# Two output chunks of the second attention loaded in other buffers, and the splits of output and up chunks one place further on

### What does this kernel compute?

```python
def swa_sink_mixer(x, w_in, sinks, t5_table, w_out):
    ...
    q, k, v = jnp.split(x @ w_in, [D_MODEL, D_MODEL + kvw], axis=-1)
    ...
    logits = jnp.einsum('bnikgd,bnjkd->bnkgij', q, kb).astype(jnp.float32)
    ...
    probs = jax.nn.softmax(jnp.concatenate([logits, sink], axis=-1), axis=-1)[..., :-1]
    o = jnp.einsum('bnkgij,bnjkd->bnikgd', probs.astype(vb.dtype), vb).reshape(B, S, D_MODEL)
    return o @ w_out

def reference(...):
    ...
        x = layer_norm(alpha * x + h, ln_mix_g[i], ln_mix_b[i])
        x = layer_norm(alpha * x + sq_relu_mlp(x, mlp_w1[i], mlp_w2[i]), ln_ffn_g[i], ln_ffn_b[i])
        gate = jax.nn.sigmoid(x @ ple_w_gate[i])
        x = x + gate * (p[i] @ ple_w_proj[i])
```

### What does the change do?

The list of more raw buffers gets another order, and its first two (raw_heads and the third of the window) are opened once the first half of the gate of layer 0 is full on TensorE; the other eight are opened two chunks later, under the old condition. Output chunks 4 and 5 go into the first two. On ScalarE and VectorE the splits of output chunks 4 to 7 and of the first up chunks move one place further ahead, and the split that VectorE made between the two statistics of the norm is gone.

```diff
@@ -65,6 +65,7 @@
 W_MORE = 6
 RAW_SLOTS = 5
 RAW_MORE = 10
+RAW_EARLY = 2
 RAW_SMALL = 3
 RAW_PARTS = range(3, 8)
 RAW_WIDE = 4
@@ -366,7 +367,7 @@
         xw = window_room("xw", 0, [P, KT, 2, WIN], F32R)
         xn = window_room("xn", 0, [P, KT, WIN])
         wh_window, wl_window, wh_split = (window_room(f"w_window{i}", i * CHW, [P, CHW], F32R) for i in range(3))
-        raw_more = [window_room(f"raw_window{i}", i * CHW, [P, CHW]) for i in range(KT * 2 * WIN // CHW)]
+        raw_windows = [window_room(f"raw_window{i}", i * CHW, [P, CHW]) for i in range(KT * 2 * WIN // CHW)]
         residual_room = region(KT * WIN)
         xres = residual_room("xres", 0, [P, KT, WIN])
         half_room = region(LO_SLOTS * WIN)
@@ -408,7 +409,7 @@
         queries = region(KT * WIN)
         qr = queries("qr", 0, [P, KT, WIN])
         xp = queries("xp", 0, [P, KT, WIN])
-        raw_more += [queries("raw_queries", 0, [P, CHW])]
+        raw_queries = queries("raw_queries", 0, [P, CHW])
 
         turns = region(2 * S)
         cosb, sinb = turns("cosb", 0, [P, S]), turns("sinb", S, [P, S])
@@ -470,7 +471,7 @@
         raw += [wide(f"raw_part{j}", j * CHW, [P, CHW]) for j in RAW_PARTS]
         raw += [wide(f"raw_wide{i}", (8 + i) * CHW, [P, CHW]) for i in range(RAW_WIDE)]
         raw += [wide("raw_spare", 15 * D, [P, CHW])]
-        raw_more += [wide("raw_heads", 13 * D, [P, CHW])] + [small_room(f"raw_small{i}", i * CHW, [P, CHW]) for i in range(RAW_SMALL)]
+        raw_more = [wide("raw_heads", 13 * D, [P, CHW]), raw_windows[2], *raw_windows[:2], raw_queries] + [small_room(f"raw_small{i}", i * CHW, [P, CHW]) for i in range(RAW_SMALL)]
         raw_more += [far(f"raw_far{i}", (6 + i) * D, [P, CHW]) for i in range(2)]
         assert len(raw_more) == RAW_MORE
         raw += raw_more
@@ -624,6 +625,9 @@
                     full(sp, ("down0", KT - 1))
                 elif n == RAW_SINCE:
 
+                    full(sp, ("gate0", FIRST - 1))
+                elif n == RAW_SINCE + RAW_EARLY:
+
                     sp.wait_ge(x_lo, 2 * KT)
                 elif n == RESIDUAL_SINCE:
 
@@ -1586,15 +1590,15 @@
                 act.sem_inc(free(job), 1)
 
             first_up = NTH["up1", 0]
-            split(NTH["swa_q", 6])
+            split(NTH["swa_o", 2 * OUT_RAW])
             query(0)
-            split(NTH["swa_q", 7])
+            split(NTH["swa_o", 2 * OUT_RAW + 1])
             warm(ACT.Exp)
-            split(NTH["swa_o", 2 * OUT_RAW + 1])
+            split(NTH["swa_o", 2 * OUT_RAW + 2])
             exps(0)
             query(1)
             turned_probs(0)
-            split(NTH["swa_o", 2 * OUT_RAW + 2])
+            split(NTH["swa_o", 2 * OUT_RAW + 3])
             heads_out(0)
             exps(1)
             exps(2)
@@ -1602,12 +1606,12 @@
             heads_out(1)
             exps(3)
             turned_probs(2)
-            split(NTH["swa_o", 2 * OUT_RAW + 3])
+            split(first_up)
             heads_out(2)
             turned_probs(3)
-            split(first_up)
+            split(first_up + 1)
             heads_out(3)
-            split(first_up + 2)
+            split(first_up + 3)
 
             def root(n):
                 act.wait_ge(mv_done, n + 1)
@@ -1624,11 +1628,11 @@
 
             warm(ACT.Sqrt)
             root(0)
-            split(first_up + 3)
+            split(first_up + 4)
             turned("x2_turn", [0])
-            split(first_up + 4)
+            split(first_up + 5)
             turned("x2_turn", range(1, QUARTERS))
-            split(first_up + 5)
+            split(first_up + 6)
             for j in range(UPS + 1):
                 if j > 0:
                     if j < UPS:
@@ -2174,7 +2178,7 @@
                 biased(g)
                 maxima(g)
             scaled_probs(0)
-            split(NTH["swa_o", 2 * OUT_RAW])
+            split(NTH["swa_o", 2 * OUT_RAW + 2])
             queries_out(1)
             biased(2)
             maxima(2)
@@ -2196,10 +2200,9 @@
                 dv.sem_inc(free(job), 1)
 
             heads_lo(2)
-            split(NTH["swa_o", 2 * OUT_RAW + 3])
-            split(first_up)
+            split(first_up + 2)
             heads_lo(3)
-            split(first_up + 1)
+            split(first_up + 3)
 
             def token_norm(n, jobs, name):
 
@@ -2215,9 +2218,7 @@
                         dv.sem_inc(free(job), 1)
                         x = acc[:, h]
                     st = dv.bn_stats(stats[:, c, :], x)
-                    if n == c == 0:
-                        split(first_up + 2)
-                    elif n == 1 and c == 0:
+                    if n == 1 and c == 0:
                         split(NTH["gate1", GATE_RAW])
                 chain(st)
                 dv.bn_aggr(mv[:], stats[:].rearrange("p a b -> p (a b)")).then_inc(mv_done, 1)
```

### What does the profiler show before the change?

The page is one execution under the profiler, slowest core; times in us unless marked ns, Lnnn a source line. Parts: engine busy times, 40 slices in busy tenths (PEclk is TensorE's granted clock), DMA queues, the critical chain, the costliest instruction groups (busy, mean ns, idle before and its releaser), DMA issues.

```text
span 651.5 us, 10164 instructions; the slowest of 8 cores (650.5 to 651.5 us)
## 1 busy us (share of the span) xinstructions
PE 645.5 (99%) x3812; PEld 590.8 (91%) x3812; DVE 473.2 (73%) x717; ACT 344.3 (53%) x548; POOL 60.8 (9%) x76
## 2 busy tenths in 40 slices
PE   9999999999999999999999999999999999999998
PEld 7888888999999999999999999999999767888866
DVE  4594452878628886687788888566378889989897
ACT  4432221366525644445377665555146777677664
POOL 0068452600000000000200000000000000000000
PEclk9999999999999999999999999999999999999999
DMA  8947336478721943788699576877298999999970
GB/s 257 319 157 217 115 99 113 113 208 230 227 97 45 261 160 108 247 276 248 190 284 293 164 228 210 260 230 230 73 285 275 329 302 308 346 334 324 338 258 32
DMA packets 40496, 143.19 MB, mean 220 GB/s; under 512 B 4800, under 2 KB 5616, under 8 KB 40448
## 3 DMA queue, kind: packets, MB, share of 16 engines
q1 hardware_dynamic: 38160, 135.55, 65.7%
q0 software_dynamic: 2288, 7.00, 4.8%
HBM read 141.22 MB, written 1.31 MB: 219 GB/s over the span
## 4 chain that ended last, share of the span: by engine, by line
PE 97%; DVE 2%; ACT 0%; issue 0%; DVEq 0%; ACTq 0%
PE ps L806 26%; PE ps L810 12%; PE ps L781 9%; PE ps L823 6%; PE ps L829 5%; PE ps L826 5%; PE ps L971 3%; PE ps L975 3%; PE ps L974 3%; PE ps L952 3%; PE ps L923 3%; PE ps L927 3%; PE ps L928 3%; PE ps L838 2%; PE ps L910 1%; PE ps L906 1%
## 5 line engine op out<-in xcount | busy, mean ns | idle before, releaser
L1315 ACT ACTIVATE wh<-raw 128x1024 fp32r<-128x1024 f32 x112 | 117.3, 1055 | 91.9 <-PE ps L806 59.6
L1706 DVE TENSOR_TENSOR wl<-raw,wh 128x1024 fp32r<-128x1024 f32 x112 | 139.3, 1256 | 27.9 <-ACT wh L1315 27.2
L806 PE MATMUL ps<-xw,wh 128*128 128x384 f32 x384 | 110.3, 360 | 0.0
L810 PE MATMUL ps<-xw,wl 128*128 128x192 f32 x384 | 96.2, 251 | 0.0
L810 PEld LDWEIGHTS ps<-xw,wl 128*128 128x128 f32 x384 | 73.3, 191 | 0.2
L806 PEld LDWEIGHTS ps<-xw,wh 128*128 128x128 f32 x384 | 72.1, 188 | 0.2
L806 PE MATMUL ps<-h,wh 128*128 128x384 f32 x208 | 60.1, 361 | 0.0
L810 PE MATMUL ps<-h,wl 128*128 128x192 f32 x208 | 52.5, 252 | 0.0
L810 PEld LDWEIGHTS ps<-h,wl 128*128 128x128 f32 x208 | 39.7, 191 | 0.0
L806 PEld LDWEIGHTS ps<-h,wh 128*128 128x128 f32 x208 | 39.0, 188 | 0.0
L923 PE MATMUL ps<-xs,wh 128*128 128x512 f32 x80 | 31.7, 397 | 0.0
(11 more groups left out here) (404 smaller groups left out, 1653.2 us busy)
## 6 DMA issues: line engine op xcount, KB each, us to landing
raw<-in_down SPq DMA_DIRECT2D x40, 512.0 KB, 5.5
raw<-in_up SPq DMA_DIRECT2D x31, 512.0 KB, 6.2
raw<-in_w_g SPq DMA_DIRECT2D x16, 512.0 KB, 4.6
raw<-in_x_tok SPq DMA_DIRECT2D x16, 512.0 KB, 5.7
raw<-in_w_v SPq DMA_DIRECT2D x16, 512.0 KB, 4.2
raw<-in_w_q SPq DMA_DIRECT2D x8, 512.0 KB, 10.0
raw_late<-in_up SPq DMA_DIRECT2D x8, 512.0 KB, 10.0
raw<-in_w_o SPq DMA_DIRECT2D x7, 512.0 KB, 10.2
```

The costliest lines, as they stand in the source:

```text
L806: first = pe.matmul(ps[:, b, 0:2 * WIN], wh[s][:, w], x, start=k == 0, stop=False)
L810: mm = pe.matmul(ps[:, b, WIN:2 * WIN], wl[s][:, w], x[:, 0], start=False, stop=k == chunks * KT - 1)
L1315: act.activation(wh[slot][:], raw[r][:], ACT.Copy).then_inc(raw_hi, 1)
L1706: dv.tensor_tensor(lo, src, hi.bitcast(F32), ALU.subtract).then_inc(raw_lo, 1)
```

### How long did it take before?

| what | before |
|---|---|
| median of 3 executions | 653.17 us (652.96 to 653.4) |
| the profiled execution's own time | 653.27 us |
| its span | 651.5 us |
| granted TensorE clock, all cores | 1.000 |
| TensorE (PE) busy | 645.5 us, 99% |
| VectorE (DVE) busy | 473.2 us, 73% |
| ScalarE (ACT) busy | 344.3 us, 53% |
| chain that ended last | PE 97%, DVE 2% |
| HBM over the span | 219 GB/s |

### What happened to the run time?

The kernel needs nearly the same time, 0.26% more.

| | before | after |
|---|---|---|
| median of 11 executions each | 653.35 us | 655.17 us |
| ratio of the times | 1 | 1.0026 (95% interval 1.0017 to 1.0034) |
| the profiled execution's own time | 653.27 us | 654.99 us |
| its span | 651.5 us | 653.2 us |
| TensorE busy | 645.5 us | 646.0 us |

Two of the changed kernel's 11 executions, at 683.96 and 750.0 us, had cores at a lower granted clock; the ratios, and the medians of 654.99 us for the changed kernel and of 653.04 and 653.23 us in the last experiment, leave such executions out.

A forecast was written before the change was run, and what follows sets the result against it. The prediction took TensorE to bound the kernel, with loads not binding. Its terms, 0.3 + 1.0 - 0.3 = 1.0 us more, took 653.17 to about 654.1 us, range 652.8 to 655.2.

The forecast's parts named there:

- Early loads bring nothing by themselves: Loads of two output chunks: landing about 12 us sooner pays only through the splits on VectorE and ScalarE.
- The front: First group's softmax: fifth output chunk's split starts at about 506.75 instead of 506.34, so it comes about 0.3 us later.
- The fourth head group's low half: End of attention: two up splits stand ahead on VectorE, low half ends at about 531.85, TensorE stands about 1.3 us.
- The norm gives back 0.3 us of that: Norm: split between statistics gone, second statistic at about 534.65 instead of 533.65, so 1.0 us of the 1.3 remains.
- The way to 651.8 us: Attention's end and norm: no stand for the low half, 1.2 us split and 0.3 us wait shed; faster had chance 0.09.
- One more up chunk ready gives back 0.3 us: Start of the up projection: one more chunk is ready, which removes TensorE's wait of 0.3 us for a split.
- within 0.2%: Whole kernel: the time stays within 0.2% of the kernel before, chance 0.58; the forecast was 0.15% slower.

The follow-up runs named there:

- the last experiment: Changed kernel with the fourth head group's low half before the third up chunk's split, three more VectorE splits put off: 653.04 us against 653.23, ratio 0.9996.

### Why the forecast had the mechanism right and the sum too small

The main cause of the loss of 1.7 us is an order of work on VectorE. In the last part of the second attention, VectorE writes the low half of the fourth head group, which TensorE needs at once. The change put a second split ahead of it, of a weight chunk that TensorE needs only some 10 us later, and that split has to wait until ScalarE has copied the chunk. ScalarE does that after the high half of the same heads. So the urgent half came at 532.39 us and TensorE stood for it, 1.17 us. With only that half moved back ahead of the split, the time fell from 654.99 to 653.92 us, 1.1 of the 1.7 us, and one more split put ahead of that half in the kernel before, with nothing else changed, took it from 653.27 to 654.53 us. The Trainium skill, page "PSUM — Partial Sum Buffer", section "Engine vs sequencer instructions", says that the queues of ScalarE and VectorE are strictly first in, first out. The traces agree: VectorE idled 1.08 us in front of the split, until ScalarE's copy was done, before it wrote the half at 532.39.

Point by point, where the lag is the start of a TensorE instruction less the start of the same one in the kernel before:

- Early loads bring nothing by themselves: right. With the loads alone the kernel took 653.42 against 653.27 us; with the splits alone 655.06 us, the whole loss.
- The front, forecast 0.3 us later: right. The split that takes the place of the eighth query chunk's on VectorE was forecast for 506.75 us and began at 506.80, and TensorE came to the first probabilities 0.35 us later than before. The chunk was misnamed: it is the sixth output chunk (number 5, counted from 0); the fifth is split at 503.85 us. The buffer that it waits for, that of the fourth query chunk, is the one whose release the forecast reckoned with.
- The fourth head group's low half, forecast to hold TensorE 1.3 us: right in kind and near in size. The trace shows a wait of 1.17 us, and TensorE's lag grows there by 1.44 us (2.17 less 0.73).
- The norm gives back 0.3 us of that, since one split between its two statistics is gone: right for this kernel. The lag fell from 2.17 to 1.84 us. But it is no gain of its own. With the half moved back ahead of the split, the lag was 0.82 us ahead of the norm and 0.82 us behind it, the split between the statistics gone as well. That is also why moving the half back won 1.1 us and not 1.44.
- The way to 651.8 us (TensorE does not stand for the low half, and the norm sheds the 1.2 us split): the same measurement speaks against it. TensorE did not stand for that half, the split was gone, and the norm shed nothing. By these two terms the figure would also have been 653.17 - 1.2 - 0.3 = 651.7 us.
- The third head group's low half: this is the term that was missing. The first up chunk's split was moved ahead of it as well, for the same reason and with the same effect, and that split waited 0.61 us for ScalarE. The half was written at 527.35 us in place of 526.60, and the lag grew by 0.35 us (0.38 to 0.73).
- One more up chunk ready gives back 0.3 us: mis-sized. The wait of 0.3 us for a split is gone, but ScalarE now stands in front of the transposed norm with a copy that waits for a free working buffer, and TensorE has a wait of 0.19 us for that transposed copy that was not there before. The lag rises by 0.32 us and falls by 0.49 us: 0.17 us back.

By the lags the sum is 0.38 + 0.35 + 1.44 - 0.33 + 0.32 - 0.49 = 1.7 us, where the forecast had 1.0. The measured time lay inside the forecast range of 652.8 to 655.2 us, near its upper end, but the loss is 0.26% (interval 0.17% to 0.34%), and "within 0.2%" had been given the best chance, 0.58. The missing term is half of the gap; the rest is 0.1 us each on the front, on the long wait and on the up projection.

With three further splits put off on VectorE, besides the fourth head group moved, the kernel took 653.04 against 653.23 us before (ratio 0.9996, 0.9985 to 1.0007). Both new waits for head groups were gone, and so was that for the first probabilities. How the remaining 0.65 us divides between the front and the third head group is read from the lags alone, since no kernel put off one without the other. The kernel still splits as many chunks ahead of the norm, so the extra work there was not what cost the time.

### What carries over to other kernels?

When work is moved "one place ahead" on an engine that runs in order, list every short operation that it now stands in front of, and check for each whether the moved work can itself be held up by another engine: one such wait in front of an urgent 0.4 us operation cost 1.3 us. Do it for every place where the order changes: here the fourth head group was checked and the third, with the same pattern, was missed (0.35 us). And where one operation is taken out of a stretch, look whether another takes its room before counting it as a gain. Loading earlier pays only where a split really waits for its load; look for the name behind the arrow before giving up buffers for it.

### What did the runs show of the hardware?

A stop of TensorE costs a little more than the idle time that the row shows. In the stream the starts of 128x512 products are 0.23 us apart and each row is 0.40 us long, so neighbouring rows overlap by 0.17 us, which the idle time of a row leaves out. After the wait of 1.17 us, moreover, the next product starts 0.34 us behind the first one, 0.11 us more than in the stream. 1.17 + 0.17 + 0.11 is 1.45 us, and the lag grew by 1.44. In the same way a wait shown as 0.16 us went with a growth of the lag of 0.35 us. The granted clock stayed at full speed through a stop of this size: it was 1.00 from 531 to 533 us on the profiled core, and 0.999 to 1.000 on all cores over the whole span.
